# Layer two's modulation units beside the first tile's routing, with bias sums and stores one unit behind the matmuls

## The chip, the cores and the metric

The kernel runs on one core of one Trainium2 chip. The metric is the device time of one execution in microseconds, lower is better. A core has five engines that each work through a list of their own, in order, and meet at semaphores: TensorE (PE, matmuls), VectorE (DVE), ScalarE (ACT), GpSimd (POOL) and SyncE (SP, which starts most of the transfers).

## What is computed

Two layers of a hybrid backbone run over five tiles of 128 tokens each, 1024 wide: tile 0 is the context pass, tiles 1 to 4 are the denoising pass, and both use the same weights. The reference, cut to one layer:

```
mod = silu(cond) @ w_ada + b_ada                      # (1024) @ (1024 x 6144), for two conditions
sh1, sc1, g1, sh2, sc2, g2 = split(mod, 6)
u = ln(x) * (1 + sc1) + sh1
mix = mixer(u)            # one input projection, GLA | mLSTM | SSD scans in two directions, output projection
x = ln(ALPHA * x + g1 * mix) * ln1_w + ln1_b
u = ln(x) * (1 + sc2) + sh2
x = ln(ALPHA * x + g2 * peer(u)) * ln2_w + ln2_b      # peer: top-16 routing over 16384 experts, 128 per token
```

The modulation `mod` depends on the conditions alone, not on the tokens. Layer one's is needed from the start, layer two's only when the second layer begins, past the middle of the run.

## The kernel before

**Modulation in units.** The vector `mod` of both layers is made in 24 units (`MODS`) of 512 columns, units 0 to 11 for layer one and 12 to 23 for layer two. For a unit SyncE loads 2 MB of `w_ada` into one of three buffers `WA` and 4 KB of bias into `BA` (`mod_load`, line 628); TensorE multiplies (line 1770, eight products of 2x512, each of which the profile shows as two) into bank 4 or 5; VectorE adds the bias (line 1008) into one of three rows `MO`; ScalarE stores the row to the table `modd` in memory (line 1531). Semaphores tie them: `m_w` counts loads, `m_pe` matmuls done, `m_dve` sums done, `m_out` stores done. SyncE asks for unit u+2 at event u, and waits there until unit u-1 is multiplied and summed, since its buffer is reused (lines 631 to 634). TensorE waits for the sum of unit u-2, whose bank it overwrites.

**The order of the work.** All other work is cut into named steps, the ticks (`tick_table`): per layer and group first the in-projection `ip` (13 blocks of weights, then gates and a convolution), then the scan `sc` (16 steps `k0` to `k15` per tile), then the mixer `mx` (output projection, norms, query projection `q0` to `q7`, scores, routing with `h…`, `tf`, `can`, `p…`, `ba…` to `smd`). The groups come in turn: tile 0 of layer one, tiles 1 to 4 of layer one, the same for layer two. `order_of_work` lays down one list for all engines: events (a modulation unit, or a pair of expert slots) are put between ticks by `spread_over`, evenly by the ticks' weights. Each engine walks this list and emits its own part of each tick and event (`walk`), so the list sets the order on every engine and queue. An engine waits in order: what stands behind a waiting instruction waits too.

**Where the units stand.** Units 0 to 3 come first; the first in-projection cannot start without them (`mod_done(3)`). Units 4 to 15 are spread over the in-projection and the scan of tile 0, units 16 to 23 over its mixer and routing. An engine does its whole part of unit u at event u. The last unit must be stored before the first expert gather, since the expert ring lies on the buffers of the units (`gather`, a wait on `m_out`). The mixer reads units 4 to 11 (`mod_done(11)`).

**Routing.** From `h0.0` on VectorE searches the 16 best of the scores in steps of four rows: `MAX8`, `FIND_INDEX8`, `MATCH_REPLACE8`, `MAX8`, `FIND_INDEX8` (lines 1363 to 1367), then it combines the candidates. Nothing else in the first tile goes on beside it but the units; from the end of the first tile on (tick `met` of the first mixer) expert gathers and all later work run.

Of the kernel before, what the change touches and what calls it, by code (L numbers as in the profile page):

```python
# [54 lines left out]
MODS = 24  # L55
# [51 lines left out]
TICK = {}  # L107
# [4 lines left out]
def spread_over(order, first, last, events):  # L112


    ws = [TICKS[i][1] for i in range(first, last + 1)]
    total, acc, i = sum(ws), 0.0, 0
    for e, ev in enumerate(events):
        goal = total * (e + 0.5) / len(events)
        t = None
        while i < len(ws) and acc + ws[i] / 2 <= goal:  # L120
            acc += ws[i]
            t = first + i
            i += 1
        if t is not None:
            order.append(("m", t))
        order.append(ev)
    order.append(("m", last))


def order_of_work():  # L130

    order = [("mod", u) for u in range(4)]
    a, b = TICK["sc", 0, "met"], TICK["mx", 0, "met"]
    spread_over(order, 0, a, [("mod", u) for u in range(4, 16)])
    spread_over(order, a + 1, b, [("mod", u) for u in range(16, MODS)])

    def tile(it, first, last, g0, g1):

        order.extend(("e", it, g) for g in range(g0))
        if last >= first:  # L140
            spread_over(order, first, last, [("e", it, g) for g in range(g0, g1)])
        order.extend(("e", it, g) for g in range(g1, PAIRS))

    plan = ((0, b + 1, TICK["mx", 1, "smd"], 0, 60),
            (1, TICK["mx", 1, "smd"] + 1, TICK["mx", 2, "smd"], 7, 58),
            (2, TICK["mx", 2, "smd"] + 1, TICK["mx", 3, "smd"], 7, 58),
            (3, TICK["mx", 3, "smd"] + 1, TICK["mx", 1, "met"], 7, 58),
            (4, TICK["mx", 1, "met"] + 1, TICK["mx", 2, "met"], 7, 58),
            (5, TICK["mx", 2, "met"] + 1, TICK["mx", 6, "smd"], 7, 60),
            (6, TICK["mx", 6, "smd"] + 1, TICK["mx", 7, "smd"], 7, 58),  # L150
            (7, TICK["mx", 7, "smd"] + 1, TICK["mx", 8, "smd"], 7, 58),
            (8, TICK["mx", 8, "smd"] + 1, TICK["mx", 3, "met"], 7, 58),
            (9, 0, -1, 0, 0))
    for row in plan:
        tile(*row)
    order.extend(("e", 10, g) for g in range(7))
    return order


ORDER = order_of_work()  # L160


def apart(it):
# [49 lines left out]
def work_beside():  # L213


    beside, now = {}, ""
    for ev in ORDER:
        if ev[0] == "m":
# [37 lines left out]
def walk(mixers, expert, mod):  # L256


    pending = next(mixers, None)
    for ev in ORDER:  # L260
        if ev[0] == "m":
# [75 lines left out]
def build(nc, io):  # L337
# [4 lines left out]
    with ctx:  # L342
        def sem(name):
            return ctx.enter_context(nc.semaphore(name))
# [42 lines left out]
        a = Area(ring_base)  # L387
# [6 lines left out]
        met = [sem(f"met{k}") for k in range(3 * len(GROUPS))]  # L394
# [127 lines left out]
        a = Area(base)  # L522
# [21 lines left out]
        a = Area(base)  # L544
        sc = []
# [10 lines left out]
        a = Area(base)  # L556
# [434 lines left out]
        def _(ve):  # L991
# [8 lines left out]
            ve.wait_ge(sem_ones, 2)  # L1000
            ve.sem_inc(passed, 1)

            def mod(u):
                ve.wait_ge(m_pe, u + 1)
                ve.wait_ge(m_w[u % 3], 32 * (u // 3 + 1))
                if u >= 3:
                    ve.wait_ge(m_out[u % 3], 16 * (u // 3))
                v_.tensor_tensor(MO[u % 3], ps[4 + u % 2][0:2, :], BA[u % 3], ALU.add).then_inc(m_dve, 1)  # L1008
# [489 lines left out]
            def mixers():  # L1498
                for r in R:
# [13 lines left out]
                    arrive(ve, "mx", r)  # L1513

            walk(mixers(), expert, mod)


        @block.scalar
        def _(ae):
# [4 lines left out]
            ae.wait_ge(sem_ones, 2)  # L1524
            ae.sem_inc(passed, 1)

            def mod(u):
                l, j = divmod(u, 12)
                ae.wait_ge(m_dve, u + 1)
                ae.sem_inc(passed, 1)  # L1530
                ae.dma_start(modd[l, :, 512 * j:512 * j + 512], MO[u % 3]).then_inc(m_out[u % 3], 16)
# [204 lines left out]
            def mixers():  # L1736
                for r in R:
# [13 lines left out]
                    arrive(ae, "mx", r)  # L1751

            walk(mixers(), expert, mod)


        @block.tensor
        def _(pe):
# [5 lines left out]
            pe.sem_inc(passed, 1)  # L1763

            def mod(u):
                pe.wait_ge(m_w[u % 3], 32 * (u // 3 + 1))
                if u >= 2:
                    pe.wait_ge(m_dve, u - 1)
                for k in range(KC):
                    i = mm(ps[4 + u % 2][0:2, :], CS2[:, 2 * k:2 * k + 2], WA[u % 3][:, 512 * k:512 * k + 512],  # L1770
                           start=(k == 0), stop=(k == KC - 1))
                i.then_inc(m_pe, 1)
# [308 lines left out]
            def mixers():  # L2081
                for r in R:
# [13 lines left out]
                    arrive(pe, "mx", r)  # L2096

            walk(mixers(), expert, mod)


# [233 lines left out]
```

## Time and profile before

| | |
|---|---|
| runs | 4667.29 us median of 3 (4654.21 to 4667.35) |
| profiled execution | 4667.6 us |
| its span | 4665.8 us |
| TensorE, VectorE, ScalarE, GpSimd busy | 77%, 67%, 23%, 45% of the span |
| mean granted TensorE clock | 0.898 of full speed |

The profile page gives busy times, slices of the span, the chain that ended last and the costliest groups; views of the trace give single instructions with their start, length and the idle time ahead of them, with what ended it. A row of the order-in-time view is start, length (both us), engine, line, operation, output and input, count. A wait is put down to what came last.

### The profile page before, as it was taken

The numbers are of one execution on the slowest core, as the hardware profiler recorded it, in microseconds if no ns is written. First come the engines' busy times: TensorE is split into PE (matmuls) and PEld (weight loads), VectorE is DVE, ScalarE is ACT, GpSimd is POOL, SyncE is SP. The second block draws the span as 40 slices with busy tenths as digits, with TensorE's granted clock in tenths as the row PEclk, the third lists the DMA queues.
The fourth block names the chain that finished last, engine by engine and source line by source line (L and its number), as shares of the span: only waits on it lengthen the run. The fifth ranks groups of instructions, "written<-read, shape, count | busy, mean of one in ns | idle before, by whom it ended". The sixth has DMA issues, their size and how long they took to land.

```text
span 4665.8 us, 39890 instructions
## 1 busy us (share of the span) xinstructions
PE 3574.5 (77%) x11372; PEld 1858.7 (40%) x11372; DVE 3125.3 (67%) x7065; ACT 1091.3 (23%) x2759; POOL 2090.5 (45%) x1816
## 2 busy tenths in 40 slices
PE   8872978667977977976667598966787787797776
PEld 3431566433423432433433257743343243343222
DVE  1236868676686686686868576867568568668555
ACT  1101234312222222222411223421222222222211
POOL 0102665445444443346756565543444344444433
PEclk9886988888999999998779798877999999999999
DMA  8565976869999999999998987785999999999998
GB/s 308 192 250 203 341 299 207 319 220 387 371 414 420 374 414 416 371 415 396 343 379 319 350 327 262 244 298 185 392 367 412 411 370 407 418 377 412 422 422 353
DMA packets 368478, 1607.93 MB, mean 345 GB/s; under 512 B 48417, under 2 KB 89633, under 8 KB 245377
## 3 DMA queue, kind: packets, MB, share of 16 engines
q0 software_dynamic: 241920, 1342.28, 73.1%
q1 hardware_dynamic: 126240, 262.99, 15.3%
q8 instruction: 91, 1.49, 0.1%
q14 instruction: 131, 1.07, 0.1%
q10 hardware_dynamic: 96, 0.10, 0.0%
HBM read 1568.02 MB, written 37.20 MB: 344 GB/s over the span
## 4 chain that ended last, share of the span: by engine, by line
PE 35%; DVE 26%; DMA 24%; issue 7%; POOL 3%; ACT 2%; SPq 1%; DVEq 0%; ACTq 0%; POOLq 0%
DMA big<-in_experts,big 19%; PE bank L2073 13%; DVE big L1466 8%; PE bank L1821 4%; PE bank L2047 3%; PE bank L1816 3%; PE bank L2018 3%; PE bank L1770 3%; POOL big L2193 2%; DVE big L1452 2%; DVE big L1365 1%; DVE big L1367 1%; DVE big L1364 1%; DMA big<-in_gnorm_w 1%; DMA big<-modd 1%
## 5 line engine op out<-in xcount | busy, mean ns | idle before, releaser
L2073 PE MATMUL bank<-big 128*128 128x512 f32 x4416 | 2155.3, 637 | 623.8 <-ACT big L1719 581.0
L1466 DVE CUSTOM_DVE_ANT_0 big<-big 128x1024 f32<-128x1024 f32 x1280 | 1550.8, 1231 | 545.2 <-DMA big<-in_experts,big 490.4
L2193 POOL DMA_INDIRECT big<-in_experts,big x880 | 1001.5, 1138 | 1352.4 <-PE bank L2073 1229.3
L2073 PEld LDWEIGHTS bank<-big 128*128 128x128 f32 x4416 | 859.0, 202 | 1853.5 <-issue 1076.8
L2199 POOL DMA_INDIRECT big<-in_peer_v,big x400 | 492.3, 1231 | 423.1 <-PE bank L2073 198.8
L2190 POOL DMA_INDIRECT big<-in_peer_u,big x400 | 469.5, 1174 | 428.4 <-DVE big L1424 189.0
L1719 ACT ACTIVATE big<-big 128x128 f32<-128x128 f32 x1104 | 388.9, 395 | 824.4 <-DVE big L1437 713.4
L1725 ACT ACTIVATE big<-big 128x2 f32<-128x2 f32 x640 | 130.2, 204 | 1413.2 <-DVE big L1466 1396.7
L1777 PE MATMUL bank<-big 128*128 128x128 f32 x240 | 47.4, 363 | 251.7 <-DVE big L1029 134.1
L1452 DVE SCALAR_TENSOR_TENSOR big<-big 128x1024 f32<-128x1024 f32 x173 | 222.1, 1284 | 9.0
L1821 PE MATMUL bank<-big 128*128 128x256 f32 x960 | 215.7, 385 | 11.0 <-DVE big L1086 6.0
L1816 PE MATMUL bank<-big 128*128 128x128 f32 (+1 forms) x768 | 217.6, 444 | 2.0 <-DMA big<-in_w_in 2.0
L1437 DVE TENSOR_TENSOR big<-big 128x2 f32<-128x2 f32 x640 | 103.4, 162 | 162.1 <-ACT big L1725 129.2
L1821 PEld LDWEIGHTS bank<-big 128*128 128x128 f32 x960 | 184.1, 193 | 41.6 <-issue 9.4
L1770 PE MATMUL bank<-big 128*2 128x512 f32 x384 | 174.1, 608 | 16.6 <-DMA big<-in_b_ada 9.3
L2047 PEld LDWEIGHTS bank<-big 128*128 128x128 f32 x1280 | 158.3, 200 | 23.0 <-issue 17.3
L2047 PE MATMUL bank<-big 128*128 128x128 f32 x1280 | 159.4, 284 | 3.7 <-DVE big L1379 3.7
L1816 PEld LDWEIGHTS bank<-big 128*128 128x128 f32 x768 | 119.8, 197 | 99.0 <-issue 96.8
L2018 PE MATMUL bank<-big 128*128 128x512 f32 x320 | 150.9, 619 | 3.9 <-DVE big L1326 3.9
L1777 PEld LDWEIGHTS bank<-big 128*128 128x128 f32 x240 | 39.2, 189 | 272.1 <-DVE big L1029 102.3
L1725 ACT ACT_TABLE_LOAD x109 | 139.8, 1283 | 13.1 <-SPq L404 10.6
L1008 DVE TENSOR_TENSOR big<-bank,big 2x512 f32<-2x512 f32 x24 | 16.3, 680 | 184.6 <-PE bank L1770 179.2
(245 smaller groups left out, 3165.6 us busy)
## 6 DMA issues: line engine op xcount, KB each, us to landing
big<-in_w_ada SPq DMA_DIRECT2D x24, 2048.0 KB
big<-in_w_in SPq DMA_DIRECT2D x48, 1024.0 KB, 9.4
big<-modd SPq DMA_DIRECT2D x34, 512.0 KB, 21.7
big<-in_w_out SPq DMA_DIRECT2D x16, 1024.0 KB, 17.6
big<-in_peer_wq SPq DMA_DIRECT2D x16, 1024.0 KB, 25.6
big<-in_experts,big POOLq DMA_INDIRECT x880, 10.8
y_d<-big SPq DMA_DIRECT2D x20, 512.0 KB, 6.9
big<-y_d SPq DMA_DIRECT2D x20, 512.0 KB, 11.3
```

The lines of the kernel that those rows point to most:

```text
L1452: v_.scalar_tensor_tensor(ACC, v, w, ACC, ALU.mult, ALU.add).then_inc(e_vd, 1)
L1466: v_.tensor_tensor_reduce(ring[:, j, 0:D], ring[:, j, 0:D], EU[it % 2], 1.0, 0.0, ALU.mult, ALU.add, DOT[:, n % 16:n % 16 + 1]).then_inc(e ...
L1719: a_.activation(DG[:, q % DIAGS * P:(q % DIAGS + 1) * P], ident, ACT.Copy, scale=AW[:, N % 16:N % 16 + 1]).then_inc(e_dg, 1)
L1770: i = mm(ps[4 + u % 2][0:2, :], CS2[:, 2 * k:2 * k + 2], WA[u % 3][:, 512 * k:512 * k + 512], start=(k == 0), stop=(k == KC - 1))
L1816: i = mm(out[:, 0:n * P], w[:, k, h * P:(h + 1) * P], UT[:, k, 0:n * P], start=(k == 0), stop=(k == KC - 1))
L1821: i = mm(out[:, 256 * (q % 2):256 * (q % 2) + 256], UT[:, k, q * P:(q + 1) * P], w[:, k, :], start=(k == 0), stop=(k == KC - 1))
L2018: i = mm(ps[2 + h][:, :], YT[:, k * P:(k + 1) * P], wo[k // 2][:, k % 2, 512 * h:512 * h + 512], start=(k == 0), stop=(k == KC - 1))
L2047: i = mm(ps[2 + h // 4][:, h % 4 * P:(h % 4 + 1) * P], wq[h // 2][:, k, h % 2 * P:(h % 2 + 1) * P], U2T[:, k * P:(k + 1) * P], start=(k == ...
L2073: i = mm(ps[4 + h][:, :], DG[:, q % DIAGS * P:(q % DIAGS + 1) * P], ring[:, n % RING, D + 512 * h:D + 512 * h + 512], start=first, stop=last)
L2190: g_.indirect_dma_start(ring[:, n % RING, 0:D], None, io["peer_u"], offset(N)).then_inc(e_gat[n % RING], 16)
L2193: g_.indirect_dma_start(ring[:, n % RING, :], None, io["experts"], offset(N)).then_inc(e_gat[n % RING], 16)
L2199: g_.indirect_dma_start(ring[:, j, D:2 * D], None, io["peer_v"], offset(N)).then_inc(e_gatv[j], 16)
```

## The change

The list changes for the first tile, and with it what VectorE and ScalarE do at an event. Units 4 to 12 are now spread over the in-projection and the scan, units 13 to 15 over the mixer up to the last query block `q7`, and units 16 to 23 over what follows it, with one event more at the end, number 24. TensorE and SyncE do unit u at event u as before (TensorE nothing at 24). VectorE and ScalarE do unit u-1 at event u, from event 5 on, and nothing at event 4 (`finished_at`).

```
+    b = TICK["mx", 0, "met"]
+    c = TICK["mx", 0, "q7"]
+    a = TICK["sc", 0, "met"]
+    spread_over(order, 0, a, [("mod", u) for u in range(4, 13)])
+    spread_over(order, a + 1, c, [("mod", u) for u in range(13, 16)])
+    spread_over(order, c + 1, b, [("mod", u) for u in range(16, MODS + 1)])
-    a, b = TICK["sc", 0, "met"], TICK["mx", 0, "met"]
-    spread_over(order, 0, a, [("mod", u) for u in range(4, 16)])
-    spread_over(order, a + 1, b, [("mod", u) for u in range(16, MODS)])
...
+def finished_at(u):
+    return None if u == 4 else u if u < 4 else u - 1
...
 # VectorE and ScalarE
-            def mod(u):
+            def mod(at):
+                u = finished_at(at)
+                if u is None:
+                    return
...
 # TensorE
             def mod(u):
+                if u == MODS:
+                    return
```

By the list, events 4 to 9 stand in the in-projection (before: 4 to 11), 10 to 12 in the scan (12 to 15), 13 to 15 in the mixer up to `q7` (16 to 19), 16 to 24 behind it (20 to 23). Line numbers of the changed kernel are 12 to 17 higher: line 1008 is 1020, line 1770 is 1787.

TensorE in the scan of tile 0, before, from the product of keys and queries (line 1913, `k5`) to the first products of `k10` (line 1941); line 1770 is a unit:

```order
L1913 MATMUL bank<-big 128x256 x4
L1770 MATMUL bank<-big 2x512 x8
L1921 MATMUL bank<-big 128x4
L1922 MATMUL bank<-big 128x128
L1921 MATMUL bank<-big 128x4
L1922 MATMUL bank<-big 128x128
L1929 MATMUL bank<-big 128x128 x8
L1770 MATMUL bank<-big 2x512 x8
L1941 MATMUL bank<-big 128x64 x8
```

The same place now (line 1787 is a unit, 1930, 1938, 1939, 1946 and 1958 are the lines above in turn):

```order
L1930 MATMUL bank<-big 128x256 x4
L1938 MATMUL bank<-big 128x4
L1939 MATMUL bank<-big 128x128
L1938 MATMUL bank<-big 128x4
L1939 MATMUL bank<-big 128x128
L1787 MATMUL bank<-big 2x512 x8
L1946 MATMUL bank<-big 128x128 x8
L1958 MATMUL bank<-big 128x64 x8
```

One unit has left this place, and the other has moved from behind `k5` and `k8` to between `k6` and `k8`.

VectorE in routing, before, from the second block of scores on; line 1008 is a unit's bias sum, 1363 to 1367 are the five steps of the search:

```order
L1363 MAX big<-big 128x8 x4
L1364 MAX_INDEX big<-big 128x8 x4
L1008 TENSOR_TENSOR big<-bank,big 2x512
L1365 MATCH_REPLACE big<-big 128x128 x4
L1366 MAX big<-big 128x8 x4
L1367 MAX_INDEX big<-big 128x8 x4
L1363 MAX big<-big 128x8 x4
L1364 MAX_INDEX big<-big 128x8 x4
L1365 MATCH_REPLACE big<-big 128x128 x4
L1366 MAX big<-big 128x8 x4
```

The same place now (1020 is the sum, 1375 to 1379 the steps):

```order
L1375 MAX big<-big 128x8 x4
L1376 MAX_INDEX big<-big 128x8 x4
L1020 TENSOR_TENSOR big<-bank,big 2x512
L1377 MATCH_REPLACE big<-big 128x128 x4
L1378 MAX big<-big 128x8 x4
L1379 MAX_INDEX big<-big 128x8 x4
L1375 MAX big<-big 128x8 x4
L1376 MAX_INDEX big<-big 128x8 x4
L1020 TENSOR_TENSOR big<-bank,big 2x512
L1377 MATCH_REPLACE big<-big 128x128 x4
```

A sum stands every five steps or so in place of every ten to twelve; the first one shown is that of unit 20 before and of unit 16 now.

## Rows read from the trace of the kernel before

**Rows 1.** page, span and the groups of lines 1770 and 1008 (busy, mean ns | idle before, releaser)

```profile
span 4665.8 us, 39890 instructions
...
L1770 PE MATMUL bank<-big 128*2 128x512 f32 x384 | 174.1, 608 | 16.6 <-DMA big<-in_b_ada 9.3
...
L1008 DVE TENSOR_TENSOR big<-bank,big 2x512 f32<-2x512 f32 x24 | 16.3, 680 | 184.6 <-PE bank L1770 179.2
```

**Rows 2.** chain of waits from 0 to 450 us, its shares by line

```profile
by line: PE bank L1770 29.0%; PE bank L1816 5.0%; PE bank L1821 4.7%; issue 4.3%; DMA big<-modd 4.2%; PE bank L2018 3.8%; PE bank L2047 3.6%; PE bank L1777 2.0%; DMA big<-in_x_in 1.8%; DMA big<-in_b_ada 1.7%; PE bank L1883 1.6%; DMA big<-in
```

**Rows 3.** TensorE in order of time, in-projection of tile 0 (1821: a block)

```profile
134.44 7.17 PE L1821 MATMUL bank<-big 128*128 128x256 f32 x32 [1.21 <-DVE big L1088]
141.54 7.04 PE L1770 MATMUL bank<-big 128*2 128x512 f32 x16
148.51 3.73 PE L1821 MATMUL bank<-big 128*128 128x256 f32 x16
```

**Rows 4.** VectorE in order of time, scan of tile 0

```profile
187.96 0.28 DVE L1205 TENSOR_TENSOR big<-big 128x128 f32<-128x128 f32 x1
...
198.23 0.68 DVE L1008 TENSOR_TENSOR big<-bank,big 2x512 f32<-2x512 f32 x1 [7.59 <-PE bank L1770]
```

**Rows 5.** transfers asked for from 0 to 440 us (KB each, median us to landing)

```profile
big<-in_w_in SPq DMA_DIRECT2D x14, 1024.0 KB, 7.9
...
big<-in_peer_wq SPq DMA_DIRECT2D x4, 1024.0 KB, 19.9
```

**Rows 6.** TensorE in order of time, scan of tile 0

```profile
168.18 7.04 PE L1770 MATMUL bank<-big 128*2 128x512 f32 x16
...
176.65 0.67 PE L1892 MATMUL bank<-big 128*128 128x256 f32 x2 [1.43 <-DVE big L1173]
...
190.38 7.82 PE L1770 MATMUL bank<-big 128*2 128x512 f32 x16
...
199.03 2.05 PE L1929 MATMUL bank<-big 128*128 128x128 f32 x16
```

**Rows 7.** TensorE in order of time, mixer of tile 0 (2047: query blocks)

```profile
238.79 9.20 PE L1770 MATMUL bank<-big 128*2 128x512 f32 x16 [5.53 <-SPq L404]
...
305.18 10.53 PE L2047 MATMUL bank<-big 128*128 128x128 f32 x80 [0.73 <-DVE big L1379]
...
332.57 20.80 PE L1770 MATMUL bank<-big 128*2 128x512 f32 x48
```

**Rows 8.** VectorE in order of time, mixer and routing of tile 0

```profile
292.52 0.68 DVE L1008 TENSOR_TENSOR big<-bank,big 2x512 f32<-2x512 f32 x1 [2.54 <-PE bank L1770]
...
339.71 0.68 DVE L1008 TENSOR_TENSOR big<-bank,big 2x512 f32<-2x512 f32 x1 [5.30 <-issue]
...
346.23 0.09 DVE L1365 MATCH_VALUE_LOAD big<-big 128x8 f32 x1
...
386.76 0.68 DVE L1008 TENSOR_TENSOR big<-bank,big 2x512 f32<-2x512 f32 x1
387.37 2.27 DVE L1416 TENSOR_TENSOR big<-big 128x2048 f32<-128x2048 f32 x1
```

**Rows 9.** stretches: PE, PEld, DVE, ACT, POOL busy us (x), PEclk, DMA share, GB/s

```profile
300.00:302.00 2.00, 0.00 (x0) 0.00 (x0) 1.97 (x2) 0.00 (x0) 0.00 (x0) 0.50 0.76 287
...
310.00:312.00 2.00, 2.00 (x21) 2.00 (x20) 0.00 (x0) 0.00 (x0) 0.00 (x0) 1.00 0.00 0
...
346.00:348.00 2.00, 2.00 (x6) 0.34 (x4) 1.71 (x12) 0.00 (x0) 0.00 (x0) 1.00 0.71 262
348.00:350.00 2.00, 2.00 (x6) 0.42 (x5) 1.68 (x12) 0.00 (x0) 0.00 (x0) 1.00 0.00 0
```

**Rows 10.** ScalarE's table load, the first gather, landing times of transfers with the table modd

```profile
387.81 1.28 ACT L1709 ACT_TABLE_LOAD   x1 [54.53 <-DVE big L1008]
...
393.56 1.12 POOL L2190 DMA_INDIRECT big<-in_peer_u,big  x1 [188.97 <-DVE big L1424]
...
DMA to landing us min/median/max: 2.1/21.6/30.5
```

More of the change, by code:

```diff
@@ L1525, in _, with mod @@
             ae.sem_inc(passed, 1)
-            def mod(u):
+            def mod(at):
+                u = finished_at(at)
+                if u is None:
+                    return
                 l, j = divmod(u, 12)
@@ L1765, in mod @@
             def mod(u):
+                if u == MODS:
+                    return
                 pe.wait_ge(m_w[u % 3], 32 * (u // 3 + 1))
```

## The prediction

> **What bounds the kernel now.** The page comes first [rows 1]: the span is 4665.8 us, the matmuls of the 24 modulation units (line 1770) keep TensorE busy for 174.1 us, and VectorE idles 179.2 us for them ahead of its bias sums (line 1008). The rest of the program hangs on one hand-over, the end of the first tile's mixer at about 394 us: the next group's in-projection waits for it, and so do the expert gathers. The question is how much earlier that hand-over comes; nothing behind it changes. Second, the chain of waits up to 450 us [rows 2]: the units' matmuls hold 29.0% of 450 us, 130 us, so most units lie on the path. Third, TensorE in order of time, stage by stage. In the in-projection it runs without a gap, units of 7.0 us between blocks, and its one idle stretch of 1.21 us waits for a copy that VectorE makes behind its own wait for a unit [rows 3]. In the scan and the mixer VectorE, ScalarE and TensorE take turns, and a unit delays all three, since VectorE stands at `m_pe` until it ends: 7.59 us of idle time before one bias sum [rows 4]. In routing (from 326 us) VectorE alone sets the pace, and TensorE has four units to do and then idles.
>
> The sum is made against the profiled execution, 4667.6 us; the median of the runs shown is 4667.29, so it stands for both. Times below are those of the trace before; what has been won earlier shifts everything behind it alike.
>
> **In-projection: 14.4 us won.** Six units stand here in place of eight (4 to 9, not 4 to 11). A unit is 7.04 us, and the next block starts 6.97 us after it [rows 3]: 14.0 us. The 1.2 us of idle time goes too, since VectorE no longer stands behind the unit. Against this stands a load: the order puts blocks 8 to 11 in one row, and block 11's weights can be asked for only when block 8 is done, two blocks or 7.1 us ahead (a block of this kind is half of the 7.17 us row). Such a load took 7.9 us [rows 5], so 0.8 us shows. Bounds: none shows (15.2); or it takes 19.9 us, as 1 MB loads did in the crowded stage [rows 5], and 12.8 show (2.4). I take the low stall, because one unit load and not a dozen others stands beside it. SyncE's loads now wait at event u for VectorE's sum there, that is until VectorE has reached that place; a unit's weights are still asked for two units ahead, some 29 us here (two units, four blocks), and cost nothing.
>
> **Scan: 9.8 us won.** Three units in place of four. The first starts at 168.18 as before [rows 6], but VectorE's first step is now ahead of it and runs beside the last sums of TensorE. So TensorE goes from the unit into its next products at 175.2, where it used to wait 1.43 us [rows 6], and VectorE's long run up to the product at 187.96 [rows 4] ends 1.4 us earlier. TensorE then has 0.8 us of small work (between 198.2 and 199.03 [rows 6]), and the second unit starts at 188.4, not 190.38. It is given the 7.82 us of the unit that stood there [rows 6], and ends at 196.2. VectorE's step behind it no longer waits (198.23 [rows 4]), it runs beside the unit. So line 1929 starts at 196.2 in place of 199.03: 2.8 us. Behind that one whole unit is missing: 7.0 more. Bounds: 7.0 (only the unit goes) and 11.2 (TensorE's 1.4 us counted again).
>
> **Mixer up to the last query block: 3.9 us won.** The unit beside the loads at 238.79 [rows 7] stays there and stays free. The unit inside the output projection stays inside it, two steps later: no change. The unit in the first statistics is gone: VectorE waited 2.54 us there and then summed for 0.68 [rows 8]; the 0.4 us of ScalarE's square root then shows, so 2.7. The unit between query blocks moves ahead of them. Before, from the transposes' end to block 5: 0.73 of copies, 10.53 and 7.0, in sum 18.2 us [rows 7]. Now the unit comes first, on an engine that has idled since 285: the granted clock was 0.50, the 1.2 GHz level, at 300 us [rows 9], and the unit at 238.79, also behind an idle stretch, took 9.20 in place of 7.04 [rows 7]. The 80 matmuls behind it then run at the pace of 21 in 2 us [rows 9], 7.8 us. That is 17.0, or 1.2 won. Bounds for this unit: 7.04 (mixer 6.1) and 14.1, all of it at 1.2 GHz (-1.0).
> The Trainium skill ("TensorE: Matmul & The Clock Gate", section "What's actually happening") states that half rate is the default and that only activity releases it. By that rule, thinning out TensorE's work speaks against this change. The granted clock [rows 9] agrees with it.
>
> **Routing: 3.4 us lost.** Nine events stand here, not four, and VectorE sums at each. The first costs nothing: at the second, behind the second step of the second block, VectorE waits for the unit that starts at 332.57, exactly as before (5.30 us of idle time [rows 8]), so it goes on at 340.3 either way. At the third, after the step that ends at 346.1 (the next starts at 346.23 [rows 8]), it meets the next unit, done at 346.5: 1.0 with the sum. The other six cost 0.55 to 0.61 each (the one at 386.76 puts off the next product by 0.61 [rows 8]), 3.5 in all; three old ones go, 1.7. Net 2.8. The units themselves need 7.0 us each, back to back from 332.57 [rows 7], at full clock [rows 9]: done at 339.5, 346.5, 353.5, 360.5, 367.5, 374.5, 381.5 and, held once by its bank, 388.4; VectorE, by its own steps and the sums ahead of them, asks for them at 335, 346, 354, 361, 372, 381, 386 and 394. From the fourth on none is waited for. Their weights: the unit load asked for at 340.5, as VectorE's sum of 339.71 ends, is over at 348 [rows 9], so it takes 7 us alone, and each is asked for 14 us or more before it is needed. Last, the store of unit 23 and with it ScalarE's table load of 1.28 us [rows 10] move from 387.5 behind the last sum at 394.8, and the exponential waits 0.6 us for the table. Unit 23's store must have landed before the first gather; such a store lands in 2.1 us at best [rows 10], at 397.0, against 393.56 [rows 10] for the gather before: 3.4 later, as late as the hand-over itself, so no further loss. Bounds: the sums hide (0.6 lost), or weights take 19.9 us as in the crowded stage: event 24 then needs two rounds of load, unit and sum (27.7 us each) from 347.2, 402.6 in place of 394.8 (11.2 lost).
>
> **Sum.** 14.4 + 9.8 + 3.9 - 3.4 = 24.7 us. 4667.6 - 24.7 = 4642.9, forecast 4643. About 0.3%, 14 us, is what a measurement of this kernel can tell from no change; the forecast is a gain of 0.53%.
>
> **Rivals.**
> *A, the in-projection is held by its weights.* For it: the blocks come closer together when units leave; all units and blocks draw on the same transfers. Against: in the trace TensorE never waited there for a weight, and two unit loads of 2 MB leave with the units. Price: the 14.4 shrinks to 2.4; the gain is 12.7, time 4655, within 0.3%. Chance 0.14.
> *B, slower: the weights of units 18 to 23 become the pace of routing.* Every load waits for VectorE's sum at its event, and VectorE waits three events later for the unit that needs it: a ring of load, 7.0 and 0.8 us, run twice from 347.2 to the last event at 394.8. It decides from 16 us per load, and eats the whole gain from 28. For it: loads in the crowded stage took 19.9 [rows 5]. Against: 7 us for the only one seen in this stage [rows 9]. At 30 us the time is about 4671. Chance 0.04.
> *C, TensorE's clock.* Unit 15 runs wholly at 1.2 GHz, 14.1 us. Then the mixer gives -1.0: gain 19.8, time 4648, still faster. Chance 0.10. The page on the clock gate, in the Trainium skill, is the rule behind it.
> My own case has 0.72. That the order doesn't do what it says is excluded by its rows above; what can fail is only what it is worth.
>
> **Numbers.** Faster 0.72 + 0.10 = 0.82, same 0.14, slower 0.04. Range: with every term at its better bound the gain is 15.2 + 11.2 + 6.1 - 0.6 = 31.9, time 4636; the high end is A at 4655. The runs shown lie up to 13 us apart, so some 5 and 2 us are added outside: 4631 to 4657. B and a part of A stay out.
>
> **What would show it.** In the profile after, TensorE's blocks without a unit between in blocks 8 to 11; the scan's products at 14 + 3 us earlier; eight units in one row after the last scores; VectorE waiting for a unit at one or two sums only; ScalarE's last store just ahead of its table load; the hand-over 24 to 25 us earlier, near 370 us, and the same spacing from there to the end. Wrong if TensorE waits in block 10 or 11 for `w_b` (A), if VectorE idles at the late sums (B), or if unit 15 lasts 14 us (C).

## The result, and the profile after

The changed kernel took 4630.44 us, the median of six runs (4619.92 to 4642.95); the kernel before, run beside it, 4659.50 (4654.21 to 4667.35). The medians lie 29 us apart; the ratio is 0.9933, 95% interval 0.9920 to 0.9946, or 31 us. The forecast was 4643 in a range from 4631 to 4657, so the direction held and the median lies 0.6 us below the range. The profiled execution took 4637.23 us.

The page of the changed kernel, span and the group of the units' matmuls; then VectorE's sums, from the view of lines for 0 to 400 us. They answer to [rows 1]:

```profile
span 4635.4 us, 39894 instructions
...
L1787 PE MATMUL bank<-big 128*2 128x512 f32 x384 | 174.5, 611 | 15.4 <-DMA big<-in_b_ada 9.3
```

```profile
L1020 DVE TENSOR_TENSOR big<-bank,big 2x512 f32<-2x512 f32 x24 | 16.3, 679 | 47.9 <-PE bank L1787 42.3 <-issue 4.8 <-DVE big L1376 0.3
```

The units cost TensorE what they did, 174.5 us. VectorE's idle time for them fell from 179.2 to 42.3, plus one stall of 4.8.

TensorE in order of time, in-projection, answering to [rows 3]; and SyncE's request for block 11's weights:

```profile
105.62 7.04 PE L1787 MATMUL bank<-big 128*2 128x512 f32 x16
112.59 14.13 PE L1838 MATMUL bank<-big 128*128 128x256 f32 x64
126.65 7.04 PE L1787 MATMUL bank<-big 128*2 128x512 f32 x16
133.62 3.73 PE L1838 MATMUL bank<-big 128*128 128x256 f32 x16
```

```profile
116.42 0.33 SPq L674 DMA_DIRECT2D big<-in_w_in  x1
```

Blocks 8 to 11 are one row of 14.13 us without a bracket: nobody waited, although the weights of the last of them were asked for only at 116.42 and needed at about 123.2 (112.59 and three quarters of 14.13).

TensorE in the mixer, answering to [rows 7] (2035: output projection, 1794: transposes, 2064: query blocks):

```profile
246.31 7.04 PE L1787 MATMUL bank<-big 128*2 128x512 f32 x16
253.28 3.70 PE L2035 MATMUL bank<-big 128*128 128x512 f32 x8
271.31 1.97 PE L1794 MATMUL bank<-big 128*128 128x128 f32 x8 [14.33 <-DVE big L1370]
273.21 8.16 PE L1787 MATMUL bank<-big 128*2 128x512 f32 x16
281.30 10.98 PE L2064 MATMUL bank<-big 128*128 128x128 f32 x96
```

Unit 15 took 8.16 us. Ahead of the transposes TensorE idles for 14.33 us, with a unit just before and a unit just behind this gap: the place for the experiments below.

Routing, one engine after another, answering to [rows 8, 10]: VectorE's first stall, TensorE's units, VectorE's last sum, ScalarE's table load, GpSimd's first gather:

```profile
307.34 0.68 DVE L1020 TENSOR_TENSOR big<-bank,big 2x512 f32<-2x512 f32 x1 [4.85 <-issue]
...
361.62 0.68 DVE L1020 TENSOR_TENSOR big<-bank,big 2x512 f32<-2x512 f32 x1
```

```profile
300.20 48.32 PE L1787 MATMUL bank<-big 128*2 128x512 f32 x112
349.13 7.04 PE L1787 MATMUL bank<-big 128*2 128x512 f32 x16 [0.61 <-DVE big L1020]
```

```profile
362.67 1.28 ACT L1724 ACT_TABLE_LOAD   x1 [61.77 <-DVE big L1020]
```

```profile
364.64 1.12 POOL L2207 DMA_INDIRECT big<-in_peer_u,big  x1 [187.77 <-issue]
```

The first gather, which marks the hand-over, stands at 364.64 against 393.56 [rows 10]: 28.9 us earlier.

The whole gain by stretches of tile 0, each read from the TensorE rows that begin and end it. "Before" and "after" are the first profiled executions; the numbers in brackets are two further traces from the runs below. For the changed kernel these are two more executions of it. For the kernel before, the first is one more execution and the second the run that moves GpSimd's products in the scan (`pool_behind_scan`); it differs from the kernel before in that wait alone.

| stretch, us | before | after | difference | forecast |
|---|---|---|---|---|
| up to the first block | 57.0 (57.2, 57.3) | 57.5 (56.9, 57.5) | +0.5 | 0 |
| blocks of the in-projection | 95.2 (95.2, 95.3) | 79.9 (79.9, 79.9) | -15.3 | -14.4 |
| to the first unit of the scan | 15.9 (15.9, 15.9) | 14.2 (14.2, 13.7) | -1.8 | 0 |
| scan, from there to its last step | 62.7 (62.7, 62.7) | 51.9 (51.9, 50.0) | -10.8 | -9.8 |
| to the output projection | 30.8 (31.7, 31.2) | 30.4 (30.8, 31.9) | -0.4 | 0 |
| to the transposes | 40.9 (40.4, 40.7) | 37.6 (37.4, 37.4) | -3.3 | -2.7 |
| to the end of the scores | 30.2 (31.6, 31.7) | 29.0 (28.9, 28.9) | -1.2 | -1.2 |
| routing, to the first gather | 60.9 (60.9, 60.9) | 64.4 (64.4, 64.4) | +3.5 | +3.4 |
| first gather | 393.6 (395.7, 395.7) | 364.6 (364.1, 363.7) | -28.9 | -24.7 |

### The profile page after: what moved, and what is told of

It is laid out like the page before. It is cut to its first block, busy times and chain, and to the rows that moved or that the text cites. A ratio compares the mean times of both kernels' runs of the same rounds, so it can differ in the third digit from the quotient of the medians.

```text
span 4635.4 us, 39894 instructions
## 1 busy us (share of the span) xinstructions
PE 3558.0 (77%) x11372; PEld 1846.4 (40%) x11372; DVE 3119.9 (67%) x7065; ACT 1090.9 (24%) x2759; POOL 2091.4 (45%) x1816
## 4 chain that ended last, share of the span: by engine, by line
PE 35%; DVE 27%; DMA 24%; issue 7%; POOL 3%; ACT 2%; SPq 1%; DVEq 0%; ACTq 0%; POOLq 0%
DMA big<-in_experts,big 19%; PE bank L2090 13%; DVE big L1478 9%; PE bank L1838 4%; PE bank L2064 3%; PE bank L1787 3%; PE bank L2035 3%; PE bank L1833 3%; POOL big L2210 2%; DVE big L1464 2%; DMA big<-modd 1%; DVE big L1377 1%; DVE big L1379 1%; DVE big L1376 1%; DMA big<-in_gnorm_w 1%
## 5 line engine op out<-in xcount | busy, mean ns | idle before, releaser
L1787 PE MATMUL bank<-big 128*2 128x512 f32 x384 | 174.5, 611 | 15.4 <-DMA big<-in_b_ada 9.3
L1740 ACT ACT_TABLE_LOAD x109 | 139.8, 1283 | 13.1 <-SPq L413 10.5
L1478 DVE DVE_READ_ACCUMULATOR2_ANT big<- 128x1 f32 x1280 | 104.0, 81 | 0.0
```

Source lines behind the costliest of these rows:

```text
L1478: v_.tensor_tensor_reduce(ring[:, j, 0:D], ring[:, j, 0:D], EU[it % 2], 1.0, 0.0, ALU.mult, ALU.add, DOT[:, n % 16:n % 16 + 1]).then_inc(e ...
```

## The experiments

The theory: two separate gains, units that leave the path and sums that no longer hold VectorE, less what routing loses. The rivals: one of the two does all; or a part of the surplus over the forecast is chance between executions. The diffs are against the changed kernel, but for one that says otherwise.

**The old places, late sums.**

```
+    spread_over(order, 0, a, [("mod", u) for u in range(4, 16)])
+    spread_over(order, a + 1, b, [("mod", u) for u in range(16, MODS)])
+    order.pop()
+    order.extend([("m", TICK["mx", 0, "oj1"]), ("mod", MODS), ("m", b)])
```

> The units stand as before (4 to 15 over the in-projection and the scan, 16 to 23 over mixer and routing, the last event behind oj1), only the sums and stores come one event later. The theory of two independent parts (units leave the path, and VectorE no longer stands behind them) expects from the late sums alone: in-projection 1.2 us (the idle stretch), scan about 3, statistics 2.5, the routing stall of 5.3 less 0.6 for its sum, together 11 to 12 us less than before, about 18 more than the changed kernel; the hand-over at 382 to 384 us of the trace. The rival, that the late sums matter only together with fewer units, expects no more than 3 us less than before. In the scan the 4x128 scan of VectorE should show whether the length of that step goes with the late sum (0.47) or with the number of units (1.34).

Measured: ratio to the kernel before 0.9977 (0.9964 to 0.9991), some 11 us. First gather at 384.12, just behind the 382 to 384 expected and 9.4 to 11.6 earlier than in the three traces before. The in-projection's blocks give 1.25 (93.99 for 95.24), the scan 3.4 (59.3 for 62.7), the stretch with the statistics 2.2, routing 3.6. VectorE's 4x128 scan took 0.47 in both directions, so its length goes with the late sum and not with the number of units. So the late sums alone win about a third; the rival that needs fewer units too falls.

**The new places, sums at once.**

```
+    order.remove(("mod", MODS))
 def finished_at(u):
-    return None if u == 4 else u if u < 4 else u - 1
+    return u
```

> The units stand as in the changed kernel, but VectorE and ScalarE do unit u at event u as before, and event 24 is gone. The theory expects the 14 us of the in-projection and 7 of the scan to stay, the other 3 to 5 us of the scan to go, and in routing a new loss: VectorE meets unit 16 at h0.0 while it is not begun, so it stands about 12 us there (294.8 to 307.2 in the trace of the changed kernel) in place of 4.85, and for a further 1 to 4 us at the next ones, since units need 7.04 and its steps between two sums 6.9. Together 12 to 18 us slower than the changed kernel, 11 to 17 faster than before. The rival, that the order of the units alone does it, expects no difference from the changed kernel within 3 us.

Measured: 0.9965 (0.9951 to 0.9979), some 16 us less than before; first gather at 381.41, 16.8 behind the changed kernel. The in-projection keeps 13.2 of its 15.3, the scan loses 3.8 against the changed kernel, and routing takes 70.5 us in place of 64.4. VectorE's row at h0.0, with TensorE's units:

```profile
317.98 0.68 DVE L1021 TENSOR_TENSOR big<-bank,big 2x512 f32<-2x512 f32 x1 [12.54 <-issue]
```

```profile
310.84 55.20 PE L1788 MATMUL bank<-big 128*2 128x512 f32 x128
```

The stall of 12.54 us is the 12 that were expected; the few at the next sums did not come. By their traces' first gather the places alone win 12.2 us, the late sums alone 9.4, both together 28.9; by the ratios 16, 11 and 31. So neither does all, and both together win more than the sum of the two: 7.3 us more by the traces, 4 by the ratios, whose intervals (some 6 us to either side) cannot tell 4 from nothing. Of the 7.3, two parts can be read from rows. In routing the two change +9.6 and -3.6 apart, +3.5 and not +6.0 together, because eight units can stand there at that price only with late sums. From the first block to the first products of the scan they win 11.5 and 1.3 apart and 15.3 together: with sums at once ScalarE, too, stands behind unit 9, so its steps on the blocks come late, and TensorE waits for one of them ahead of the last block (as the changed kernel does not):

```profile
136.28 3.71 PE L1839 MATMUL bank<-big 128*128 128x256 f32 x16 [1.68 <-ACT big L1584]
```

The other 2.3 are the sum of pieces of either sign (up to 1.9), most of them in stretches that differ as much between executions of one kernel.

**Each kernel once more, for its trace.** No edit.

> The kernel before, once more, for its trace alone. Open: how much of the difference between the two traces is chance between two executions. If the early clock of the scan (first products from 157.25 to the unit at 168.18, 10.93 us before and 9.13 after) belongs to the change, this trace shows about 10.9 again, with the granted clock near 0.50; if it is chance, it can come near 9.1. The start of unit 4 was at 47.71 before and 47.02 after: a spread of that size between two traces of one kernel makes those 0.7 us chance. VectorE's TENSOR_TENSOR_SCAN of 4x128 should take 1.34 and 0.61 again, if what lengthens it is the work that the order puts beside it, and 0.47 if it was an accident of one run.

> The changed kernel, once more, for its trace alone. If the 1.8 us at the head of the scan (9.13 from its first products to its first unit, in place of 10.93) belong to the change, this trace shows 9.1 again, with the granted clock risen before the unit starts; if they were chance, it shows 10 to 11. The scan from its first products to its last step should again be near 54.1 us (66.7 before), the hand-over near 365.5. Expected, if the excess of 2.8 us in the scan is the change's own: 54 to 55; if it is chance: up to 57.

Measured: the kernel before again takes 9.05 us at the head of its scan (from the first row of line 1883 to the first unit), the changed one again 7.17, as if this belonged to the change. But kernels that share the changed list up to there spread over the same two values: 6.65 to 7.24 in six traces, 8.96 to 9.00 in three. One of them, with both edits of the last experiments below, took 7.24 in one execution and 9.00 in the other. What differs is when the granted clock rises. The changed kernel, and the next experiment (columns: stretch, its us, TensorE busy and its instructions, granted clock, share of the DMA engines, GB/s):

```profile
146.00:148.00 2.00, 2.00 (x11) 0.50 0.35 94
148.00:150.00 2.00, 2.00 (x15) 0.70 0.36 111
150.00:152.00 2.00, 2.00 (x17) 1.00 0.70 197
```

```profile
148.00:150.00 2.00, 2.00 (x12) 0.50 0.42 127
150.00:152.00 2.00, 2.00 (x11) 0.50 0.44 123
152.00:154.00 2.00, 2.00 (x11) 0.57 0.98 323
```

Both work through the same instructions from about 144 us on; in one the clock goes from 0.50, the 1.2 GHz level, to 1.00 at 148 to 150, in the other only at 152 to 154. The 1.8 us of that stretch is therefore not shown to be the change's, and goes down as chance. That the change makes the early rise more frequent is not excluded: all three traces of the list before rose late (9.01 to 9.05), six of nine with the changed list early, and both runs with half of the change early too (7.13 and 7.15). Unit 4, behind an idle stretch (7.5 to 9.2 us over all traces), the query blocks (10.53 in the first trace before, 11.94 and 12.05 in the others) and the scan of the changed kernel (51.9, 51.9 and 50.0, with unit 11 at 8.31, 8.29 and 7.04) differ between executions as well. VectorE's 4x128 scan took 1.34 and 0.61 again in the kernel before, so those lengths were no accident of one run.

**GpSimd beside VectorE's scan.** In the traces before, two VectorE steps of the scan were longer than after. VectorE, then GpSimd, of the kernel before:

```profile
178.31 1.34 DVE L1186 TENSOR_TENSOR_SCAN big<-big 4x128 f32<-4x128 f32 x1
179.69 0.58 DVE L1187 TENSOR_TENSOR big<-big 4x1 f32<-4x1 f32 x1
180.21 1.21 DVE L1190 TENSOR_TENSOR big<-big 128x1024 f32<-128x1024 f32 x1
```

```profile
178.34 1.04 POOL L2141 TENSOR_TENSOR big<-big 128x512 f32<-128x512 f32 x1 [16.37 <-ACT big L1635]
179.66 0.61 POOL L2149 TENSOR_TENSOR big<-big 128x256 f32<-128x256 f32 x1 [0.27 <-POOL big L2141]
180.54 1.98 POOL L2141 TENSOR_TENSOR big<-big 128x512 f32<-128x512 f32 x1 [0.27 <-POOL big L2149]
```

And of the changed kernel:

```profile
160.16 0.47 DVE L1198 TENSOR_TENSOR_SCAN big<-big 4x128 f32<-4x128 f32 x1
160.66 0.15 DVE L1199 TENSOR_TENSOR big<-big 4x1 f32<-4x1 f32 x1
```

```profile
153.48 1.04 POOL L2158 TENSOR_TENSOR big<-big 128x512 f32<-128x512 f32 x1 [6.54 <-ACT big L1650]
```

GpSimd waits for ScalarE's exponentials, and these for VectorE's copies. Before, all of that stood behind a unit's sum and so came at once, beside VectorE's scan, 3.1 us after the unit's end (175.22). With the late sum it runs beside the unit, 2 us after its start (151.50). Two runs move it: into the scan in the changed kernel, and out of it in the kernel before. The edit of the first (the second, in the kernel before, waits for `s_dve[1]`, step `mn`):

```
 # GpSimd, tick k3
+                        if it == 0:
+                            ge.wait_ge(s_dve[0].sem, s_dve[0].at(it, "g4r"))
+                            ge.sem_inc(passed, 1)
```

> The changed kernel with one wait added: in the scan of the first tiles of both conditions' start (tile 0 of layer one) GpSimd's two products wait for VectorE's copy ahead of its 4x128 scan, so that they run beside that scan again, as they did before (178.3 to 183.4 us there). If GpSimd's products beside VectorE are what lengthened the scan (1.34 and 0.61 in place of 0.47) and the 4x1 step behind it (0.58 in place of 0.15), these lengths come back, in sum 1 to 2 us over both directions, and GpSimd's own product may take up to 1.98 in place of 1.04. The rival, that VectorE's steps were longer because they came right behind a unit's sum or by accident, expects 0.47 and 0.15 as in the changed kernel. Nobody on the path waits for GpSimd's products, which are needed only at the state update.

Measured, in the changed kernel with the products beside the scan:

```profile
162.54 0.47 DVE L1198 TENSOR_TENSOR_SCAN big<-big 4x128 f32<-4x128 f32 x1
163.05 0.82 DVE L1199 TENSOR_TENSOR big<-big 4x1 f32<-4x1 f32 x1
```

```profile
162.68 1.17 POOL L2161 TENSOR_TENSOR big<-big 128x512 f32<-128x512 f32 x1 [14.90 <-DVE big L1195]
```

The 4x128 scan started 0.14 us ahead of GpSimd and kept its 0.47; the 4x1 step behind it took 0.82 in place of 0.15 and ended at 163.87, as GpSimd's product did (163.85). VectorE's run from line 1193's first row to line 1221's took 7.28 us, 5.67 in the changed kernel: 1.6 longer. Of that 1.1 reached TensorE's next unit (20.06 us from the start of unit 10 to that of 11, 18.99 in the changed kernel).

> The kernel before with one wait added: in tile 0's first scan GpSimd's two products wait for VectorE's 4x1 step of the second direction, so that nothing of GpSimd runs beside the two 4x128 scans. The counterpart of the run that put them beside. If GpSimd beside VectorE is what lengthened VectorE's chain there (from the product at 177.67 to line 1205's first row at 185.02 in the trace before), the 4x128 scans take 0.47 both times and the 4x1 steps 0.15, and the chain is 1.6 to 1.9 us shorter, unless GpSimd's products, now beside the later steps, lengthen those by as much. The rival, that the added bias sum ahead of them did it, expects 1.34 and 0.58 again.

Measured, in the kernel before with the products later:

```profile
178.64 0.47 DVE L1186 TENSOR_TENSOR_SCAN big<-big 4x128 f32<-4x128 f32 x1
...
183.26 0.98 DVE L1204 TENSOR_TENSOR big<-big 128x128 f32<-128x128 f32 x1
...
184.74 2.11 DVE L1209 SCALAR_TENSOR_TENSOR big<-big 32x128 f32<-32x128 f32 x4 [0.30 <-ACT big L1625]
```

```profile
182.03 2.06 POOL L2144 TENSOR_TENSOR big<-big 128x512 f32<-128x512 f32 x1 [19.73 <-ACT big L1618]
```

The scan step is at 0.47 again and the 4x1 step at 0.15, in both directions, so the bias sum ahead of them was not the cause. The run to line 1205's first row took 6.2 us, 7.4 before: 1.2 shorter, not 1.6 to 1.9, since GpSimd's products now meet other steps (0.98 for 0.27, 2.11 for 1.22); to the second row of line 1205 it took 10.7 us, 10.3 before. So the cost follows GpSimd's products wherever they meet VectorE, both with their operands in SBUF, the core's memory for tiles. The Trainium skill ("SBUF — State Buffer", section "Who interferes with whom") states that VectorE, in an instruction with two inputs in SBUF, and GpSimd, in one that reads SBUF, hold a shared port in turn, whole instructions long, and that who comes first keeps the other waiting. The rows agree on either side: GpSimd's 1.98 and 2.06 began inside VectorE's step of 1.21, and VectorE's 4x1 steps of 0.58 and 0.82 began inside a product of GpSimd and ended with it. One row doesn't fit by its start: the scan step of 1.34 began 0.03 us ahead of GpSimd's product, and was still the one that took longer.

In the kernel before, none of this lies on the path. ScalarE's exponentials do: from the table load behind the unit's sum to 188.25 they stand in one row without a wait (the last ones are shown), and TensorE's second product of keys and queries waits for them. In the changed kernel their first half runs beside the unit, and what is left waits for VectorE:

```profile
176.32 1.28 ACT L1632 ACT_TABLE_LOAD   x1 [23.65 <-DVE big L1008]
...
187.13 1.12 ACT L1615 ACTIVATE big<-bank,big 128x128 f32<-128x128 f32 x4
```

```profile
188.40 2.04 PE L1913 MATMUL bank<-big 128*128 128x256 f32 x4 [0.47 <-ACT big L1615]
```

```profile
162.18 1.06 ACT L1639 ACTIVATE big<-big 128x1024 f32<-128x1024 f32 x1 [3.80 <-DVE big L1204]
```

From the start of the scan's first unit to that second product TensorE takes 20.2 us in the three traces before (one of them with GpSimd's products later) and in the new places with sums at once; it takes 16.0 in the three traces of the changed kernel and in the old places with late sums, and 17.0 in the changed kernel with the products beside VectorE. So the late sum decides: of the 4.3 us won up to here, 3.2 come from the exponentials begun beside the unit and 1.1 from GpSimd's products leaving VectorE.

**What is left in the changed kernel.** Two edits: units 14 and 15 into TensorE's gap of 14.33 us, and the events of routing to places that VectorE reaches when the unit is done.

```
-    spread_over(order, a + 1, c, [("mod", u) for u in range(13, 16)])
+    order.extend([("m", TICK["mx", 0, "y1"]), ("mod", 13), ("m", TICK["mx", 0, "out3"]), ("mod", 14),
+                  ("m", TICK["mx", 0, "stb"]), ("mod", 15), ("m", c)])
```

```
-    spread_over(order, c + 1, b, [("mod", u) for u in range(16, MODS + 1)])
+    for u, t in enumerate(("h1.1", "h2.1", "h3.2", "p0.0", "p1.0", "p1.2", "oh0", "oh1", "oj1"), 16):
+        order.extend([("m", TICK["mx", 0, t]), ("mod", u)])
+    order.append(("m", b))
```

> The changed kernel with events 14 and 15 elsewhere: 14 behind the output projection's last step, 15 behind the second statistics, so that TensorE does units 14 and 15 in the stretch in which it waits for VectorE (257 to 271 us in the changed kernel), in place of inside the output projection (7.04) and ahead of the query blocks (8.16). If a unit on TensorE costs what it delays the chain, both become free: 7.04 + 8.16 less 0.3 for a sum on VectorE's chain, about 14 to 15 us faster than the changed kernel, with unit 15 done at about 264 and the transposes at 264.3. If unit 15's weights come late, or VectorE waits for unit 14 at event 15, it is 5 to 9. The rival, that the output projection is held by its own weights, so that taking the unit out of it gains nothing, expects 8.

Measured: 0.9911 (0.9888 to 0.9934), first gather at 354.11, 10.5 ahead of the changed kernel. TensorE:

```profile
253.95 7.04 PE L1788 MATMUL bank<-big 128*2 128x512 f32 x16
261.99 7.04 PE L1788 MATMUL bank<-big 128*2 128x512 f32 x16 [1.00 <-DMA big<-in_b_ada]
268.96 1.10 PE L1795 MATMUL bank<-big 128*128 128x128 f32 x8
270.79 10.96 PE L2065 MATMUL bank<-big 128*128 128x128 f32 x96 [0.73 <-DVE big L1392]
```

From the output projection's start to the query blocks it takes 33.8 us in place of 47.5: 13.8, just under the 14 to 15. That the first gather shows 10.5 and not 13.8 lies ahead of the output projection, where this trace is 3.3 later: 1.2 up to the first block, 1.8 in the scan's head and 0.9 between the scan and the output projection, less 0.6 in the scan. All of these are of the size by which executions of one kernel differ.

> The changed kernel with the events of routing put by hand behind h1.1, h2.1, h3.2, p0.0, p1.0, p1.2, oh0, oh1 and oj1: the first two stand five steps later each, at a place that VectorE reaches when the unit is done. The theory says that the stall of 4.85 us ahead of the sum of unit 16 is the only one in routing, and that no unit comes later than its sum asks for it if the events stand so: 4 to 5 us faster than the changed kernel, the hand-over at about 360.6. The rival, that the units themselves (eight of 7.04 us from 300.2, done at 356.5) or their weights are the pace of routing, expects less than 2 us, with new stalls at the late sums.

Measured: first gather at 358.36, 6.3 earlier; routing 59.1 us in place of 64.4, so 5.3 of it is the edit's, a little over the expected. Its sums have no stall left, and TensorE's units stand in one row:

```profile
301.04 0.68 DVE L1022 TENSOR_TENSOR big<-bank,big 2x512 f32<-2x512 f32 x1
...
307.46 0.68 DVE L1022 TENSOR_TENSOR big<-bank,big 2x512 f32<-2x512 f32 x1
```

```profile
299.18 55.20 PE L1789 MATMUL bank<-big 128*2 128x512 f32 x128
```

Its time alone cannot show 5 us: 0.9930 (0.9907 to 0.9953).

> Both of the last two edits at once. If they act at different places they add up: 18 to 20 us faster than the changed kernel, about 1% below the kernel before. If routing is paced by the loads of unit weights, which here share the transfers with loads that come earlier, it is less than the sum by what VectorE then waits at the sums.

Measured: 0.9905 (0.9883 to 0.9927); first gather at 345.31, 19.3 earlier, about the 13.8 and 5.3 of the two stretches. Then again, beside the changed kernel on one chip:

> The changed kernel again, timed beside the next two on one chip. Expected from its two traces, whose hand-over lies 29 to 31 us ahead of that of the two traces before: 29 to 31 us faster, ratio 0.9934. The rest of the run, behind the first gather, lies between 4254 and 4274 us in the ten traces so far, without order by kernel: if that is scatter, the ratio stays; if the change moves something behind the hand-over, it leaves 0.9925 to 0.9945.

> Units 14 and 15 in TensorE's idle stretch and the sums of routing later, again, beside the changed kernel on one chip. Its trace had the first gather at 345.31 in place of 364.64 and 364.13: 18.8 to 19.3 us earlier. If the rest of the run does not care, it is 19 us faster than the changed kernel.

Measured: the changed kernel 4632.64 us, 0.9929 (0.9906 to 0.9951); with both edits 4610.74, 0.9888 (0.9865 to 0.9912), 22 us faster than the changed kernel and about 50 faster than before. This is the fastest version found.

**One unit more into a gap**, unit 12 from the scan to behind the mixer's loads:

```
     spread_over(order, 0, a, [("mod", u) for u in range(4, 13)])
+    order.remove(("mod", 12))
+    order.extend([("m", TICK["mx", 0, "ld"]), ("mod", 12)])
```

> The same with unit 12 behind the mixer's loads instead of behind k12: TensorE idles there from 206 to 231 us but for unit 13. If the unit is free there, the scan loses one unit from its path, 7 us more: first gather near 338, 26 us faster than the changed kernel. Against it: the weights of units 14 and 15 are then asked for behind the mixer's loads, some 40 us later, and may hold unit 14 or 15 past 264, or the loads of the query blocks' weights; then the gain is smaller by that, 0 to 7.

Measured: 4615.5 us, 0.9903 (0.9881 to 0.9925); first gather at 346.84, no better than without. The scan's last step is 7.2 us earlier (196.08 for 203.32), and TensorE gives it back:

```profile
251.59 15.44 PE L1792 MATMUL bank<-big 128*2 128x512 f32 x32 [8.33 <-DMA big<-in_b_ada]
```

```profile
229.54 2.45 SPq L650 DMA_DIRECT2D big<-in_w_ada  x1
```

Unit 14 waits 8.33 us: its weights were asked for at 229.54, behind the mixer's loads, some 40 us later than with unit 12 in the scan. The gap was free for the matmuls, not for the loads that the order moves with them.

## Why the prediction was right and wrong

**Right:** the sign and, but for the head of the scan, about the size of each stretch, and the rivals. *A* (weights hold the in-projection) is refuted by the row of 14.13 us. *B* (a ring of loads in routing) is refuted by routing's +3.5, forecast +3.4, with the one stall (4.85, forecast 5.3) where it was put. *C* (unit 15 all at 1.2 GHz) is refuted by its 8.16 us; the forecast had 9.2. The stretch with the statistics gave 3.3 for 2.7.

**Right by luck.** *The query blocks, 1.2 for 1.2.* Two errors nearly cancel. The unit took 8.16 for 9.2. The 80 matmuls behind it were to take 7.8 "at the pace of 21 in 2 us", but a stretch's row counts every matmul that touches the stretch; 96 took 10.98, so 80 take 9.15. And the trace before that was used is the shortest of three here (30.2, 31.6, 31.7). *The store of unit 23, "2.1 us at best".* The landing times of [rows 10] are those of loads from `modd`; no view gives one of a store. The first gather began 2.3 us after the end of the last sum (362.30), close to the 2.2 that the forecast had.

**Wrong, the anchor.** "The sum is made against the profiled execution, 4667.6 us; the median of the runs shown is 4667.29, so it stands for both." Both were high: the median of six runs is 4659.50, of three later sets of 11 to 21 runs 4656.11 to 4662.15, and single runs reach from 4644.60 to 4683.57. That is 7.8 of the 12.6 us by which 4643 missed. With three runs 13 us apart, two of them close together, the median was no better known than the runs' spread; the range got 5 us for it on its low side; with 8 it would have held the time.

**Wrong, the size, 4.8 us more than forecast** (29.1 against 24.3 between 4667.3 and 4643). By the traces:
- *In-projection, "so 0.8 us shows".* Nothing showed. The two units and the idle stretch went in full, 15.3 us. The step took 7.9 us for a load [rows 5], the median of 14 over the whole first 440 us. In this stretch of the trace before, the loads of that kind took 5.7, and 5.1 in the changed kernel (90 to 135 us). The same view of the trace before for 95 to 150 us:

```profile
big<-in_w_in SPq DMA_DIRECT2D x5, 1024.0 KB, 5.7
```

- *Scan, "line 1929 starts at 196.2 in place of 199.03: 2.8 us".* It won 3.6 there, and 10.8 in all for 9.8. The step had the wrong path. It moved VectorE's run 1.4 us forward at an unchanged length and let TensorE's second unit follow; but in the trace before the unit followed ScalarE's exponentials, and it was their start beside the unit that won most of this. It also left out the second product of keys and queries (line 1913, 2.04 us), which stands ahead of the small work: moved by 1.4 it ends at 189.0, and the unit could begin at 189.8, not 188.4. That 188.4, 20.2 us behind the first unit, came near the 20.06 measured with GpSimd's products beside VectorE is therefore luck. The rest, down to 18.99, is that these products left VectorE: its run started 1.5 us earlier and was 1.9 shorter (8.4 for 10.3 us). Part of this was lost again: unit 11 took 8.31 where 7.82 was given. The trace showed the long rows and the row of exponentials; the prediction did not ask what ran beside the chain that it moved.
- *The scan's head, 1.8*, forecast at nothing: by the clock, in the first pair of traces, and not shown to be the change's.

What lies behind the hand-over was forecast at nothing. From the first gather to the end of the span the traces give 4271 to 4274 us (before, three), 4262 to 4271 (changed, three), 4254 to 4261 (the versions with an edit in the gap or in routing, five). The traces alone would hint at a few us more there for the later lists. The runs don't: between before and changed their medians give 28 to 29 us, their ratios 31 and 33, the hand-over 29 to 32. Why single executions differ by 10 to 20 us behind it stays open, and was not tried.

## What to carry to other kernels

Let an engine finish another engine's piece one piece late: VectorE's wait goes, and the producer may then stand where the consumer is busy: sums at once stalled it for 12.5 us there. Put side work into the idle stretch of the engine that does it, between the row that ends ahead of the gap and the row that waits behind it (14 us for two units here), and follow the loads that move with it (8.3 us given back by one). Before moving a chain of one engine's steps, ask which engine the waiting row waits for: here it was ScalarE, not VectorE. Price a load by the stretch in which it runs, and state the size of a gain against a median of many runs, not against the one execution that the profile shows.

## What the runs showed of the hardware that was not expected

The granted clock of a list that is unchanged up to there rises at different moments: from 0.50 to 1.00 from 148 us on in one execution and from 152 on in another, worth 1.8 us at this place.
VectorE's smallest step, 4x1, took 0.15, 0.58 or 0.82 us, by whether a GpSimd product had begun before it; GpSimd's own product took 1.04 to 2.06 in the same way. Small steps of a chain pay for the other engine's large one.
